# Turning query rows by transposes, with their halves added by VectorE

### Which function is being tuned?

```python
h = x @ w_in                                  # x: 512 x 2048
cq = rms_norm(h[..., :512], q_norm)
ckv = rms_norm(h[..., 512:1024], kv_norm)
k_rope = h[..., 1024:]
q = (cq @ w_uq).reshape(B, S, 16, 128 + 64)   # 512 -> 3072
q_nope, q_rope = q[..., :128], q[..., 128:]
q_rope = apply_rope(q_rope, cos, sin)
...                                           # attention, output projection
h = layer_norm(ALPHA * x + y, g0, b0)
h = layer_norm(ALPHA * h + square(relu(h @ w1)) @ w2, g1, b1)
```

### Which lines change?

The four products of a fold become four transposes of 128x128, which leave both halves side by side in all 512 columns of bank 5. VectorE adds the halves by a reduction (128x512 to 128x256) from the bank into a new tile `q_sum` in SBUF, two buffers deep. All readers of the folded result (ScalarE's scaling, squaring, copying and rotary swap, VectorE's low parts and rotary products) now read `q_sum` and wait for `q_summed`. The next turn waits for the sum of the one before, in place of its last reader. VectorE's sums are put between its splits of weights.

```diff
@@ -161,6 +161,7 @@
         place[0] += 10 * KB
         squares = at("squares", area_x + 8 * KB, [P, LORA])
         cq_sq, cq_sum = at("cq_sq", area_x + 14 * KB, [P, KL, OWN]), at("cq_sum", area_x + 15 * KB, [P, 2, OWN])
+        q_sum = at("q_sum", area_x, [P, 2, 4, OWN])
         kr_rows, kr_turning = at("kr_rows", area_k + 32 * KB, [P, S]), at("kr_turning", area_k + 34 * KB, [P, S])
         w_kr = at("w_kr", area_k + 24 * KB, [P, KD, 2, ROPE], f32r)
         rot_q, swap_q = at("rot_q", area_x + 14 * KB, [P, PAIRS, OWN]), at("swap_q", area_x + 16 * KB, [P, PAIRS, OWN])
@@ -225,7 +226,7 @@
         kr_turned, kr_summed = sem("kr_turned"), sem("kr_summed")
         kr_hi_made, kr_lo_made, qn_cleared = sem("kr_hi_made"), sem("kr_lo_made"), sem("qn_cleared")
 
-        uq_kept, uq_folded = sem("uq_kept"), sem("uq_folded")
+        uq_kept, uq_folded, q_summed = sem("uq_kept"), sem("uq_folded"), sem("q_summed")
         uk_kept, uk_folded = sem("uk_kept"), sem("uk_folded")
         qn_hi, qn_lo = sem("qn_hi"), sem("qn_lo")
         qr_swapped, qr_turned, qr_hi, qr_lo = sem("qr_swapped"), sem("qr_turned"), sem("qr_hi"), sem("qr_lo")
@@ -389,10 +390,10 @@
             act.activation(rows[:, 0, :], bank[:, 7, :], ACT.Copy).then_inc(cq_kept, 1)
             act.wait_ge(table_loaded, 16)
             split(UNIT_OF["uq", 0], UNIT_OF["uq", 1])
-            act.wait_ge(cq_folded, 1)
+            act.wait_ge(q_summed, 1)
             for k in range(KL):
-                act.activation(cq_t[:, k, 0, :], bank[:, 5, OWN * k:OWN * k + OWN], ACT.Copy, scale=gain_q[:, k:k + 1]).then_inc(cq_hi, 1)
-            act.activation(cq_sq[:, :, :], bank[:, 5, 0:KL * OWN].rearrange("p (k n) -> p k n", k=KL), ACT.Square).then_inc(cq_squared, 1)
+                act.activation(cq_t[:, k, 0, :], q_sum[:, 1, k, :], ACT.Copy, scale=gain_q[:, k:k + 1]).then_inc(cq_hi, 1)
+            act.activation(cq_sq[:, :, :], q_sum[:, 1, :, :], ACT.Square).then_inc(cq_squared, 1)
             split(UNIT_OF["kv", 7])
             act.wait_ge(var_made, 1)
             act.activation(cq_stat[1], cq_stat[0], ACT.Sqrt).then_inc(root_made, 1)
@@ -406,16 +407,16 @@
                 act.activation(rows[:, i % 2, :], bank[:, 6 + i % 2, :], ACT.Copy, scale=cq_stat[4]).then_inc(uq_kept, 1)
 
             def keep_nope(i):
-                act.wait_ge(uq_folded, i + 1)
+                act.wait_ge(q_summed, i + 2)
                 pairs = qn[:, 0, 2 * i:2 * i + 2, :].rearrange("p c (j n) -> p c j n", j=3)
-                act.activation(pairs[:, :, 0:3:2, :], bank[:, 5, 0:4 * OWN].rearrange("p (c j n) -> p c j n", c=2, j=2), ACT.Copy).then_inc(qn_hi, 1)
+                act.activation(pairs[:, :, 0:3:2, :], q_sum[:, i % 2, :, :].rearrange("p (c j) n -> p c j n", c=2), ACT.Copy).then_inc(qn_hi, 1)
 
             def swap_rotary(r):
 
-                act.wait_ge(uq_folded, 5 + r)
+                act.wait_ge(q_summed, 6 + r)
                 for q in range(4):
-                    act.activation(swap_q[32 * q:32 * q + 32, 4 * r:4 * r + 4, :].rearrange("p h n -> p (h n)"),
-                                   bank[32 * (q ^ 1):32 * (q ^ 1) + 32, 5, 0:4 * OWN], ACT.Copy).then_inc(qr_swapped, 1)
+                    act.activation(swap_q[32 * q:32 * q + 32, 4 * r:4 * r + 4, :], q_sum[32 * (q ^ 1):32 * (q ^ 1) + 32, r, :, :], ACT.Copy)\
+                       .then_inc(qr_swapped, 1)
 
             def keep_rotary(r):
                 act.wait_ge(qr_turned, 3 * r + 3)
@@ -731,14 +732,21 @@
                 link(dve.scalar_tensor_tensor(out=tmp, in0=tmp, scalar=3.0, in1=inv, op0=ALU.subtract, op1=ALU.mult))
                 dve.tensor_scalar(result, tmp, -0.5, None, ALU.mult).then_inc(scale_made, 1)
 
+            def sum_halves(n):
+
+                both = bank[:, 5, :].rearrange("p (i h n) -> p i n h", i=4, h=2)
+                dve.reduce_sum(q_sum[:, (n + 1) % 2, :, :], both, AX.X).then_inc(q_summed, 1)
+
             split(*range(8))
             split(*range(8, UNIT_OF["kv", 7]))
             dve.wait_ge(table_loaded, 16)
+            dve.wait_ge(cq_folded, 1)
+            sum_halves(0)
             dve.wait_ge(cq_hi, KL)
 
             dve.wait_ge(cq_squared, 1)
             for k in range(KL):
-                dve.scalar_tensor_tensor(out=cq_t[:, k, 1, :], in0=bank[:, 5, OWN * k:OWN * k + OWN], scalar=gain_q[:, k:k + 1],
+                dve.scalar_tensor_tensor(out=cq_t[:, k, 1, :], in0=q_sum[:, 1, k, :], scalar=gain_q[:, k:k + 1],
                                          in1=cq_t[:, k, 0, :].bitcast(f32), op0=ALU.mult, op1=ALU.subtract).then_inc(cq_lo, 1)
             for twin in range(2):
                 dve.reduce_sum(cq_sum[:, twin, :], cq_sq[:, :, :].rearrange("p k n -> p n k"), AX.X).then_inc(cq_summed, 1)
@@ -753,14 +761,14 @@
                 if i == 0:
                     dve.wait_ge(qn_cleared, 1)
                 high, low = (qn[:, part, 2 * i:2 * i + 2, :].rearrange("p c (j n) -> p c j n", j=3)[:, :, 0:3:2, :] for part in range(2))
-                dve.tensor_tensor(low, bank[:, 5, 0:4 * OWN].rearrange("p (c j n) -> p c j n", c=2, j=2), high.bitcast(f32), ALU.subtract)\
+                dve.tensor_tensor(low, q_sum[:, i % 2, :, :].rearrange("p (c j) n -> p c j n", c=2), high.bitcast(f32), ALU.subtract)\
                    .then_inc(qn_lo, 1)
 
             def turn_rotary(r):
 
                 pairs = slice(4 * r, 4 * r + 4)
                 dve.wait_ge(qr_swapped, 4 * r + 4)
-                dve.tensor_tensor(rot_q[:, pairs, :], bank[:, 5, 0:4 * OWN].rearrange("p (h n) -> p h n", h=4),
+                dve.tensor_tensor(rot_q[:, pairs, :], q_sum[:, r, :, :],
                                   cos_q.unsqueeze(1).broadcast_to([P, 4, OWN]), ALU.mult).then_inc(qr_turned, 1)
                 dve.tensor_tensor(swap_q[:, pairs, :], swap_q[:, pairs, :], sin_q.unsqueeze(1).broadcast_to([P, 4, OWN]), ALU.mult)\
                    .then_inc(qr_turned, 1)
@@ -779,12 +787,18 @@
 
             for i in range(N_UQ):
                 ahead = UNIT_OF["uq", 4] + 3 * i
-                split(ahead, ahead + 1)
+                split(ahead)
+                if i:
+                    dve.wait_ge(uq_folded, i)
+                    sum_halves(i)
+                split(ahead + 1)
                 if 1 <= i <= 4:
                     keep_nope(i - 1)
                 elif i == 5:
                     turn_rotary(0)
                 split(ahead + 2)
+            dve.wait_ge(uq_folded, N_UQ)
+            sum_halves(N_UQ)
 
             def keep_abs(p):
                 dve.wait_ge(qa_hi, p + 1)
@@ -1052,10 +1066,10 @@
                 last.then_inc(used, n_used)
 
 
-            def fold_rows(x):
+            def turn_rows(x):
 
                 for i in range(4):
-                    last = pe.matmul(bank[:, 5, OWN * i:OWN * i + OWN], x[:, P * i:P * i + P], fold, start=True, stop=True, skip_group_check=True)
+                    last = pe.transpose(bank[:, 5, P * i:P * i + P], x[:, P * i:P * i + P], ident)
                 return last
 
             def latent_block(k, t):
@@ -1100,11 +1114,8 @@
             def fold_queries(i):
 
                 pe.wait_ge(uq_kept, i + 1)
-                if 1 <= i <= 4:
-                    pe.wait_ge(qn_lo, i)
-                elif i == 5:
-                    pe.wait_ge(qr_turned, 1)
-                fold_rows(rows[:, i % 2, :]).then_inc(uq_folded, 1)
+                pe.wait_ge(q_summed, i + 1)
+                turn_rows(rows[:, i % 2, :]).then_inc(uq_folded, 1)
 
             def up_key_step(p):
@@ -1128,7 +1139,7 @@
                     pe.wait_ge(qa_lo, p)
                 else:
 
-                    pe.wait_ge(qr_turned, 4)
+                    pe.wait_ge(q_summed, N_UQ + 1)
                 for f in range(KL):
                     dst = bank[:, 5, P * f:P * f + P].rearrange("p (b h n) -> p h b n", b=TT, h=2)
                     last = pe.transpose(dst, rows[:, p % 2, P * f:P * f + P], ident)
@@ -1160,7 +1171,7 @@
 
             pe.wait_ge(cq_kept, 1)
             pe.wait_ge(table_loaded, 16)
-            fold_rows(rows[:, 0, :]).then_inc(cq_folded, 1)
+            turn_rows(rows[:, 0, :]).then_inc(cq_folded, 1)
             keys_step(6)
             pe.wait_ge(cq_lo, KL)
             pe.wait_ge(cq_summed, 2)
```

### Where does the old version spend its time?

How to read it: one execution, slowest core, us unless ns; L and a number is a source line. 1 busy time by engine, 2 the same in 40 slices (tenths; PEclk the granted TensorE clock), 3 DMA queues, 4 the chain that set the end, 5 groups by cost and what they waited for, 6 DMA issues and landing times.

```text
span 577.8 us, 6153 instructions; the slowest of 8 cores (575.9 to 577.8 us)
## 1 busy us (share of the span) xinstructions
PE 497.3 (86%) x2178; PEld 351.9 (61%) x2178; DVE 473.4 (82%) x542; ACT 422.5 (73%) x541; POOL 1.2 (0%) x6
## 2 busy tenths in 40 slices
PE   4899999999998739888888888888999999878773
PEld 3578887789975536556555655565556566445442
DVE  2669765976799958989898888889699999778776
ACT  3568776845898758787878787878598998666662
POOL 0000000000000000000000000000000000000000
PEclk9999999999999959999999999999799999998997
DMA  8999999416999999999999999999999999999981
GB/s 221 341 348 339 339 345 327 186 73 219 291 335 337 344 343 341 329 339 344 345 339 344 330 345 331 344 342 345 339 344 337 329 346 342 337 349 343 321 291 41
DMA packets 25670, 180.89 MB, mean 313 GB/s; under 512 B 2852, under 2 KB 2852, under 8 KB 4136
## 3 DMA queue, kind: packets, MB, share of 16 engines
q1 hardware_dynamic: 25640, 180.50, 92.4%
HBM read 179.97 MB, written 0.52 MB: 312 GB/s over the span
## 4 chain that ended last, share of the span: by engine, by line
DVE 35%; PE 35%; DMA 15%; ACT 9%; issue 4%; SPq 1%; ACTq 0%
DVE parts L710 29%; PE bank L1050 9%; ACT parts L383 7%; PE bank L1051 7%; DMA spare<-w_down 6%; DMA raw<-w_down 6%; PE bank L1066 5%; DMA raw<-w_kv 4%; PE bank L1354 2%; PE bank L1039 2%; PE bank L1041 2%; PE bank L1040 2%; PE bank L1058 1%; DVE small L940 1%; PE bank L1074 1%
## 5 line engine op out<-in xcount | busy, mean ns | idle before, releaser
L710 DVE TENSOR_TENSOR parts<-raw,parts 128x1024 fp32r<-128x1024 f32 x203 | 238.2, 1218 | 40.2 <-ACT parts L383 40.1
L383 ACT ACTIVATE parts<-raw 128x1024 fp32r<-128x1024 f32 x203 | 206.0, 1052 | 37.4 <-DMA raw<-w_down 16.9
L710 DVE TENSOR_TENSOR parts<-spare,parts 128x1024 fp32r<-128x1024 f32 x111 | 130.0, 1217 | 21.1 <-ACT parts L383 21.0
L1050 PE MATMUL bank<-parts,h_t 128*128 128x512 f32 x256 | 113.0, 441 | 27.7 <-DVE parts L710 24.7
L1050 PE MATMUL bank<-parts,hid_t 128*128 128x512 f32 x256 | 114.9, 449 | 19.5 <-DVE parts L710 19.2
L383 ACT ACTIVATE parts<-spare 128x1024 fp32r<-128x1024 f32 x111 | 112.2, 1051 | 21.8 <-PE bank L1051 12.3
L1051 PE MATMUL bank<-parts,hid_t 128*128 128x512 f32 x256 | 103.2, 403 | 0.0
L1051 PE MATMUL bank<-parts,h_t 128*128 128x512 f32 x256 | 102.0, 398 | 0.0
L1050 PEld LDWEIGHTS bank<-parts,h_t 128*128 128x128 f32 x256 | 48.7, 190 | 71.5 <-DVE parts L710 55.2
L1050 PEld LDWEIGHTS bank<-parts,hid_t 128*128 128x128 f32 x256 | 49.3, 193 | 69.2 <-DVE parts L710 54.3
L1051 PEld LDWEIGHTS bank<-parts,hid_t 128*128 128x128 f32 x256 | 49.7, 194 | 6.9
(11 more groups left out here) (177 smaller groups left out, 535.9 us busy)
## 6 DMA issues: line engine op xcount, KB each, us to landing
raw<-w_down SPq DMA_DIRECT2D x41, 1024.0 KB, 24.0
raw<-w_up SPq DMA_DIRECT2D x38, 1024.0 KB, 12.1
spare<-w_up SPq DMA_DIRECT2D x26, 1024.0 KB, 12.7
spare<-w_down SPq DMA_DIRECT2D x22, 1024.0 KB, 23.3
raw<-w_o SPq DMA_DIRECT2D x9, 1024.0 KB, 11.1
raw<-w_kv SPq DMA_DIRECT2D x7, 1024.0 KB, 22.3
spare<-w_o SPq DMA_DIRECT2D x7, 1024.0 KB, 8.7
raw<-w_uq SPq DMA_DIRECT2D x6, 1024.0 KB, 24.1
```

Of the source, the lines that this page charges most:

```text
L383: act.activation(high, landed_cols, ACT.Copy).then_inc(hi_made, 1)
L710: dve.tensor_tensor(low, landed_cols, high.bitcast(f32), ALU.subtract).then_inc(lo_made, 1)
L1050: pe.matmul(bank[:, b, :], left(x[:, k, :, :]), hi(u)[:, cols], start=start and i == 0, stop=False, skip_group_check=True)
```

### What were the times without the change?

| | before |
|---|---|
| time, median of 3 runs | 581.76 us (580.42 to 583.62) |
| the profiled execution: span of its slowest core | 577.8 us |
| spans of its 8 cores | 575.9 to 577.8 us |
| TensorE matmul busy | 497.3 us (86%) |
| VectorE busy | 473.4 us (82%) |
| ScalarE busy | 422.5 us (73%) |
| DMA | 180.89 MB, mean 313 GB/s |

### What did the forecast say?

TensorE is the chain from 32 to 96 us; a handover 1.6 us later, losing the first turn's 0.40 us, against 2.4 us from six turns nets 0.8 us: 581.0 us, range 578.8 to 583.2 us.

### What happened to the run time?

The kernel needs nearly the same time, 0.43% more.

The changed kernel took 585.38 us (median of 12 runs; 581.77 to 596.12) against 582.4 us for the kernel before in the same comparison. The ratio is 1.0043, with a 95% interval of 1.0024 to 1.0062: slower by about 2.5 us, where 581.0 us was forecast.

What follows compares the result with a forecast made beforehand.

Steps and rivals of the forecast that it cites:

- TensorE's saving of 0.40 us for each turn: 32 to 96 us: each fold costs 0.84 us on TensorE, four transposes 0.44 us; seven turns save 2.8 us.
- The first handover is late: After the latent query rows' fold: no slack, VectorE's new 0.56 us sum ends the handover near 46.7 us, 1.6 us later.
- What follows the wait: TensorE after the first handover: no slower rate was priced; six later turns give back 2.4 us by 96 us.
- Six sums in idle time of VectorE: Later six turns: sums of about 0.56 us fall in VectorE's idle time, feeding only the next step some 6 us later.
- It passes on to the end: DMA's buffers wait for the attention, then it streams from about 150 us; the end comes the same 0.8 us earlier.
- sums behind splits: VectorE carries delay into splits, ScalarE waits for sums; another 1.5 to 2 us of gaps, kernel about 583 us.

### Why was the prediction wrong?

The main cause of the measured loss is the turn of the latent query rows, the first of the seven. Its sum lengthens the one handover on which TensorE was already waiting (from these rows over ScalarE and VectorE back to TensorE's product of the square sums), and behind that wait TensorE's clock falls to its lower level on most cores. With only this turn changed, and six as before, the kernel was 1.0045 (1.0027 to 1.0062) of the time before. With only this turn undone it was 0.9965 (0.9948 to 0.9983), faster than before. The whole change was 1.0043 (1.0024 to 1.0062), 2.5 us slower, where 0.8 us faster was forecast.

Two steps of the prediction failed, the rate of TensorE behind the wait and the rotary sums. Step by step:

- **TensorE's saving of 0.40 us for each turn: right.** With only the four middle turns changed the kernel was 0.9968 (0.9953 to 0.9983) of the time before, 1.9 us, where 1.6 us would be forecast. On the two cores whose clock held TensorE's busy time fell by 2.9 us (2.8 forecast).
- **The first handover is late: right in mechanism, small in size.** The forecast had it 1.6 us later. From the end of VectorE's splits to TensorE's next product it took 2.3 us in the mean of the cores before and 4.2 us on all cores after, 1.9 us more. The sum took 0.69 us and not 0.56: that figure came from a piece of the chain of waits, which can hold less than the whole instruction (the same reduction over 512 elements has a full length of 0.69 us in the kernel before). From the end of the sum to TensorE's product it took 3.5 us and not 3.28. The Trainium skill has a form for the addition of two float32 operands of N elements on VectorE, measured there as 691 ns at 512 ("VectorE: DVE Perf Modes", the section on the TRN2 errata); the sum here is another instruction, a reduction over 512 elements, and its 686 ns lie within 1% of that.
- **What follows the wait: missing, and the larger step that failed.** The sum of the prediction priced the wait as a wait and let TensorE go on behind it at the old rate. On 10 of the 16 cores of the two traces of the changed kernel, the granted clock behind the wait fell to about 0.5 to 0.8 in the windows of 4 us between 44 and 52 us. The stretch, which is the same work up to the fold of the rotary key rows, then took 50.5 to 52.0 us, against 48.9 us where the clock held. That is 1.6 us on eight of those cores and 3 us on two. With the wait filled by 20 transposes and nothing else changed, the clock was at 1.00 on all eight cores and the stretch took 48.9 us on all. This shows that an idle TensorE brings the fall, and what it costs in the stretch. That this comes back in the kernel's time is not shown: the filled kernel was 1.0002 (0.9986 to 1.0018), but on a chip on which the changed kernel was not timed, and on the chip that they shared it took 582.1 and 582.3 us, against 581.1, 581.7 and 588.6 us without the filling.
- **Six sums in idle time of VectorE: right for four, wrong for two, the other step that failed.** The forecast took the page to show VectorE 70 to 80% busy (its digits from 29 to 87 us are 6, 9, 7 and 6 tenths), and took every sum to feed a step some 6 us later. The rotary sums feed ScalarE's swap at once, and the last stands behind the products of the turn before and a split in VectorE's order: ScalarE waited 1.93 us, and TensorE was idle for 1.5 of the 20 us from 76 to 96 us, on all cores, where before it was idle for 0.1. With the rotary turns as folds that idle time was gone (19.9 us busy). The wait eats the 0.8 us that the two turns save and some 0.6 us more, by the stretch of 48.9 us with them and 48.2 to 48.3 us without them. The prediction named sums behind splits as its way to a slower kernel, and gave it little weight.
- **It passes on to the end: right.** DMA's pause stands where it stood, and the slowest profiled core ended 2.2 us later after its rotary-key fold had come 2.2 us later (97.5 and 95.3 us). From that fold to the end a core took 481.9 us before and 481.7 us after, in the mean of eight, each core within 1.3 us of it.

The account of one core, from these numbers: the handover costs 1.9 us; the stretch behind it is 1.2 us shorter where the clock holds, which leaves 0.7 us; where it falls, 1.6 us come on top, which makes 2.3 us. So the miss of 3.1 us on such a core, from 0.8 us faster to 2.3 us slower, is 1.6 us of clock, 1.2 us that the six later turns did not give back (1.2 us and not 2.4), and 0.3 us of handover. The measured loss was 2.5 us. A kernel whose time is that of its slowest core is likely to get the second kind: in each of the two traces at least four of eight cores had it.

One thing stays open. On one chip the first turn alone cost 2.6 us and the six others alone gave back 2.1 us. Added up that is 0.6 us slower, 1.001, and the whole change measured 1.0043 on another chip. With the first turn and the four middle ones changed, and only the rotary ones folds, the kernel was 1.0006 (0.9989 to 1.0023). Either the turns cost more together than one by one, or the chip, whose clock stood at 0.81 in stretches ahead of the wait, hides part of the loss. The changed kernel was not run on that chip, so no run decides.

### What carries over to other kernels?

Work taken from a full engine is worth its time only where the replacement does not stand in a handover on which that engine already waits: look for the place with no slack, and change the others (here the four middle turns alone give 1.9 us). Price a new wait of TensorE by what its clock does behind it too, and look at every core: here four to six of eight drew the worse case, and the slowest core sets the time. Run each part of a change on the chip on which the whole was timed. And read lengths of instructions from the views that give them, not from pieces of the chain of waits, and judge whether a sum finds its engine free by that engine's order of work, not by its busy share.

### What did the runs show that was not expected?

- In the changed kernel TensorE waited some 2 us in a stream of products that was otherwise nearly full, and behind that wait its granted clock stood at its lower level for up to 4 us, on some cores and not on others of one and the same execution (6 of 8, and 4 of 8).
- Twenty transposes of the identity in that wait held the clock at 1.00 on all eight cores.
- On chip two all cores showed a granted clock of 0.81 in stretches of the kernel's dense part, and often one pair of cores of a die did while the other pair stood at 1.00. On chip three the changed kernel stood at 1.00 there, but with only the middle four turns changed cores 0 and 1 were at 0.81 from 36 to 56 us, beside cores 2 and 3 at 1.00. Cores that were at 0.81 ahead of the wait seldom fell to the lower level behind it: in the kernel with the rotary turns undone six cores were at 0.81 and held 0.94 or more from 48 to 52 us, and the two at 1.00 fell to 0.60 and 0.61. With the latent turn alone changed one core fell from 0.81 to 0.63.
